# Head blocks written straight into the out-projection's operands, and a wait per block in the in-projection

### Which function is being tuned?

```python
mixed, ctx_tensors = mixer(modulate(rmsnorm(x, g1), sh1, sc1))   # in-projection h @ w_in, then the heads
x = x + gt1 * mixed
...
def merge_heads(o_a, o_b, o_c, o_d, w_out):
    B, L = o_c.shape[:2]
    cat = jnp.concatenate([o_a.reshape(B, L, NA_WIDTH), o_b.reshape(B, L, DIFF_WIDTH), o_c,
                           o_d.reshape(B, L, SWA_WIDTH)], axis=-1)
    return cat @ w_out
```

### What was edited?

The upper and lower parts of three blocks of the first chunk (2 and 3, the B heads, and 7, the second D pair) are written straight into `h_hi` and `h_lo`, counted by two new semaphores `o_dh` and `o_dl`; they are neither stored nor read back. The ring of two buffers is then numbered across layers. SyncE reads blocks 0 and 1 of that chunk while the last heads are being made, and block 6 after the last B store; chunks 1 and 2 are read as before, after the first two units of `w_out`. In the in-projection the wait for `n_lo` (the lower parts of the norm) moves from the first group of a chunk into its loop over the blocks.

```diff
@@ SyncE, end of attention
-            store_out("B", 0, 0)
             reciprocals(NV - 1)
-            for x in range(1, 2 * NCH):
-                store_out("B", x % 2, x // 2)
-            for cc in range(NCH):
-                store_out(JOBS[NJ - 1][0], JOBS[NJ - 1][1], cc)
-
-
-            load_unit(sp, l, NU_IN, w_out_v[l, :, :, 0:UW])
             for s in range(NAO_RING):
-                sp.wait_ge(ao_out[s], (l + 1) * (NAO // NAO_RING) * 32)
+                sp.wait_ge(ao_out[s], ring_total(l, s, STORED_B) * 32)
                 settle(sp)
             sp.wait_ge(pv_done, (l + 1) * STEPS)
             settle(sp)
-            for c, (c0, n) in enumerate(CHUNKS):
-                if c == 1:
-                    load_unit(sp, l, NU_IN + 1, w_out_v[l, :, :, UW:2 * UW])
+
+            def heads_in(c, k0, k1_):
+                c0, n = CHUNKS[c]
+                for part, dst in ((0, h_hi), (1, h_lo)):
+                    sp.dma_start(dst[:, k0:k1_, c0:c0 + n].bitcast(F32), s_o[part, k0 * P:k1_ * P, c0:c0 + n].rearrange(
+                        "(k p) n -> p k n", p=P)).then_inc(o_in[c], 16)
+
+            heads_in(0, 0, 2)
+            for x in range(2, 2 * NCH):
+                store_out("B", x % 2, x // 2)
+            heads_in(0, 6, 7)
+            for cc in range(1, NCH):
+                store_out(JOBS[NJ - 1][0], JOBS[NJ - 1][1], cc)
+
+
+            sp.wait_ge(o_dl, (l + 1) * 3)
+            settle(sp)
+            load_unit(sp, l, NU_IN, w_out_v[l, :, :, 0:UW])
+            load_unit(sp, l, NU_IN + 1, w_out_v[l, :, :, UW:2 * UW])
+            for s in range(NAO_RING):
+                sp.wait_ge(ao_out[s], ring_total(l, s) * 32)
+                settle(sp)
+            for c in range(1, NCH):
                 sp.wait_ge(f_o, l * NCH * 2 + (0, 4, 6)[c])
-                for part, dst in ((0, h_hi), (1, h_lo)):
-                    for k0, k1_ in ((0, 4), (6, 8)):
-                        sp.dma_start(dst[:, k0:k1_, c0:c0 + n].bitcast(F32), s_o[part, k0 * P:k1_ * P, c0:c0 + n].rearrange(
-                            "(k p) n -> p k n", p=P)).then_inc(o_in[c], 16)
+                settle(sp)
+                heads_in(c, 0, 4)
+                heads_in(c, 6, 8)
@@ ScalarE (the second D pair is treated alike, into block KT - 1)
             def upper_sub(x):
                 n = CHUNKS[x // 2][1]
                 act.wait_ge(sn_o, l * 6 + x + 1)
-                upper_out(NAO - NCH * 3 + x, sn_t[x][:, :n], n)
+                if x < 2:
+                    act.activation(h_hi[:, 2 + x, 0:n], sn_t[x][:, :n], ACT.Copy).then_inc(o_dh, 1)
+                    return
+                upper_out(STORED_B + x - 2, sn_t[x][:, :n], n)
@@ VectorE
+            def lower_direct(i, k, src, n):
+
+                dve.wait_ge(o_dh, l * 3 + i + 1)
+                dve.tensor_tensor(h_lo[:, k, 0:n], src, h_hi[:, k, 0:n].bitcast(F32), ALU.subtract).then_inc(o_dl, 1)
@@ TensorE, in-projection, in the loop over k
+                    if u == 0 and g["m"] == 0:
+                        pe.wait_ge(n_lo, (l * 2 * NCH + g["c"]) * KT + k + 1 + CREDIT)
@@ and before the group
-                if g["unit"] == 0 and g["m"] == 0:
-                    pe.wait_ge(n_lo, (l * 2 * NCH + g["c"] + 1) * KT + CREDIT)
@@ TensorE, out-projection
                     pe.wait_ge(o_in[c], (l + 1) * 64)
+                    if c == 0:
+                        pe.wait_ge(o_dl, (l + 1) * 3)
```

More of the change, by code:

```diff
@@ L487, with ring_uses, ring_slot, ring_total @@
 PAIRS = [v for v in range(NV) if JOBS[v * NCH][0] != "B"]
-NAO, NAO_RING = (len(PAIRS) + 2) * NCH, 2
+NAO, NAO_RING = (len(PAIRS) + 2) * NCH - 3, 2
+STORED_B = (len(PAIRS) - 1) * NCH
+def ring_uses(l, idx):
+    return (l * NAO + idx) // NAO_RING
+def ring_slot(l, idx):
+    return (l * NAO + idx) % NAO_RING
+def ring_total(l, s, idx=NAO):
+    return sum(1 for g in range(l * NAO + idx) if g % NAO_RING == s)
 PAIR_OUT_AT = {FIRST_SLOT[(v + 1) * NCH] + 2: v for v in range(NV - 1)}
@@ L809, in trunk @@
     den_in, den_rdy, rden_out, rden_in = sem("den_in"), sem("den_rdy"), sem("rden_out"), sem("rden_in")
+    o_dh, o_dl = sem("o_dh"), sem("o_dl")
     ao_h, ao_l, o_diff = sem("ao_h"), sem("ao_l"), sem("o_diff")
@@ L821, in pair_index @@
     def pair_index(v, c):
-        return (PAIRS.index(v) if v < NV - 1 else NAO // NCH - 1) * NCH + c
+        return PAIRS.index(v) * NCH + c if v < NV - 1 else NAO - NCH + c
     def settle(e):
@@ L1262, in store_out @@
                 i = stored[0]
-                s = i % NAO_RING
+                s = ring_slot(l, i)
                 c0, n = CHUNKS[c]
@@ L1465, in _ @@
             pool.wait_ge(ao_l, (l + 1) * NAO)
+            pool.wait_ge(o_dl, (l + 1) * 3)
             for u in range(NU_OUT):
@@ L1468, in _ @@
                     for s in range(NAO_RING):
-                        pool.wait_ge(ao_out[s], (l + 1) * (NAO // NAO_RING) * 32)
+                        pool.wait_ge(ao_out[s], ring_total(l, s) * 32)
                         settle(pool)
@@ L1690, in upper_out @@
             def upper_out(idx, src, n):
-                s = idx % NAO_RING
-                if idx >= NAO_RING:
-                    act.wait_ge(ao_out[s], l * (NAO // NAO_RING) * 32 + (idx // NAO_RING) * 32)
+                s = ring_slot(l, idx)
+                if ring_uses(l, idx):
+                    act.wait_ge(ao_out[s], ring_uses(l, idx) * 32)
                 act.activation(ao_hi[s][:, :n], src, ACT.Copy).then_inc(ao_h, 1)
@@ L1698, in upper_pair @@
                 act.wait_ge(o_mul, l * NV + v + 1)
+                if v == NV - 1 and c == 0:
+                    act.activation(h_hi[:, KT - 1, c0:c0 + n], o_ad[:, c0:c0 + n], ACT.Copy).then_inc(o_dh, 1)
+                    return
                 upper_out(pair_index(v, c), o_ad[:, c0:c0 + n], n)
@@ L2085, in lower_out @@
                 dve.wait_ge(ao_h, l * NAO + idx + 1)
-                s = idx % NAO_RING
+                s = ring_slot(l, idx)
                 dve.tensor_tensor(ao_lo[s][:, :n], src, ao_hi[s][:, :n].bitcast(F32), ALU.subtract).then_inc(ao_l, 1)
+            def lower_direct(i, k, src, n):
+                dve.wait_ge(o_dh, l * 3 + i + 1)
+                dve.tensor_tensor(h_lo[:, k, 0:n], src, h_hi[:, k, 0:n].bitcast(F32), ALU.subtract).then_inc(o_dl, 1)
             def lower_pair(v, c):
                 c0, n = CHUNKS[c]
+                if v == NV - 1 and c == 0:
+                    lower_direct(2, KT - 1, o_ad[:, c0:c0 + n], n)
+                    return
                 lower_out(pair_index(v, c), o_ad[:, c0:c0 + n], n)
@@ L2166, in _ @@
                                          in1=prob[-1][:, x % 2, :n], op0=ALU.mult, op1=ALU.mult).then_inc(sn_o, 1)
-                lower_out(NAO - NCH * 3 + x, sn_t[x][:, :n], n)
+                if x < 2:
+                    lower_direct(x, 2 + x, sn_t[x][:, :n], n)
+                else:
+                    lower_out(STORED_B + x - 2, sn_t[x][:, :n], n)
             for c in range(NCH):
```

### What does the profiler show before the change?

One profiled execution on the slowest core, in us unless ns is written; L12 is line 12 of the kernel. 1 busy time (PEld: TensorE's weight loads), 2 busy tenths in 40 slices (PEclk: granted clock), 3 DMA queues, 4 the chain that ended last, 5 costly groups with the idle time before them and its releaser, 6 DMA issues. The chain is left out here.

```text
span 3811.0 us, 47904 instructions
## 1 busy us (share of the span) xinstructions
PE 3604.6 (95%) x19082; PEld 2705.1 (71%) x19082; DVE 2051.8 (54%) x3224; ACT 802.9 (21%) x1284; POOL 1150.2 (30%) x728
## 2 busy tenths in 40 slices
PE   6999899889999999999989998988899999999998
PEld 4788433446888888888868963344488888888886
DVE  5223555654666666666573156556536555545455
ACT  3111344451200000000032124544311000000003
POOL 0010589672211111111131128987331111111113
PEclk8999899899999999999999999999999999999998
DMA  6754253335112212212215544234421011011111
GB/s 228 246 178 134 64 138 96 113 110 187 39 50 78 74 44 78 78 39 78 68 55 168 162 128 106 83 106 110 152 87 45 34 45 36 32 45 45 34 34 56
DMA packets 267718, 350.45 MB, mean 92 GB/s; under 512 B 66878, under 2 KB 194064, under 8 KB 267368
## 3 DMA queue, kind: packets, MB, share of 16 engines
q1 hardware_dynamic: 236560, 332.75, 27.9%
q10 hardware_dynamic: 30936, 14.64, 1.8%
HBM read 279.99 MB, written 72.16 MB: 92 GB/s over the span
## 5 line engine op out<-in xcount | busy, mean ns | idle before, releaser
L2371 PE MATMUL bank<-h_hi,w_hi 128*128 128x512 f32 (+1 forms) x2496 | 905.6, 363 | 30.6 <-issue 26.0
L2372 PE MATMUL bank<-h_lo,w_hi 128*128 128x512 f32 (+1 forms) x2496 | 889.7, 356 | 0.0
L2373 PE MATMUL bank<-h_hi,w_lo 128*128 128x512 f32 (+1 forms) x2496 | 889.6, 356 | 0.0
L2189 DVE SCALAR_TENSOR_TENSOR xT<-bank,mods,xT 128x512 f32<-128x512 f32 (+1 forms) x816 | 533.8, 660 | 268.1 <-PE bank L2373 256.4
L2371 PE MATMUL bank<-m_hi,w_hi 128*128 128x512 f32 (+1 forms) x1536 | 555.4, 362 | 18.0 <-DVE xT L2189 17.7
L2371 PEld LDWEIGHTS bank<-h_hi,w_hi 128*128 128x128 f32 x2496 | 476.0, 191 | 112.5 <-issue 43.9
L2373 PE MATMUL bank<-m_hi,w_lo 128*128 128x512 f32 (+1 forms) x1536 | 550.0, 358 | 0.0
L2372 PE MATMUL bank<-m_lo,w_hi 128*128 128x512 f32 (+1 forms) x1536 | 549.3, 358 | 0.0
L2372 PEld LDWEIGHTS bank<-h_lo,w_hi 128*128 128x128 f32 x2496 | 476.3, 191 | 72.1 <-issue 5.3
L2373 PEld LDWEIGHTS bank<-h_hi,w_lo 128*128 128x128 f32 x2496 | 475.6, 191 | 67.1
L920 POOL TENSOR_SCALAR w_hi<-stage 128x2048 fp32r<-128x2048 f32 x90 | 173.5, 1928 | 1050.1 <-issue 526.9
(11 more groups left out here) (210 smaller groups left out, 4092.6 us busy)
## 6 DMA issues: line engine op xcount, KB each, us to landing
stage<-in_w_mlp SPq DMA_DIRECT2D x64, 1024.0 KB, 5.3
nx_w<-in_w_ada SPq DMA_DIRECT2D x16, 1536.0 KB, 9.3
stage<-in_w_in SPq DMA_DIRECT2D x18, 1024.0 KB, 6.3
ada_h<-in_w_ada SPq DMA_DIRECT2D x16, 1024.0 KB, 8.1
rope_t<-in_k_rope SPq DMA_DIRECT2D x28, 512.0 KB, 4.4
rden<-s_rden ACTq DMA_DIRECT2D x28, 320.0 KB, 4.6
ada_w<-in_w_ada SPq DMA_DIRECT2D x4, 2048.0 KB
stage<-in_w_out SPq DMA_DIRECT2D x8, 1024.0 KB, 6.5
```

Of the source, the lines that this page charges most:

```text
L2189: dve.scalar_tensor_tensor(out=x, in0=bank[:, bk, :n], scalar=mods[l][:, gate + k, cd:cd + 1], in1=x, op0=ALU.mult, op1=ALU.add).then_inc( ...
L2371: x = pe.matmul(out, a_hi, b_hi, start=first, stop=False)
L2372: pe.matmul(out, a_hi, b_lo, start=False, stop=False)
L2373: return x, pe.matmul(out, a_lo, b_hi, start=False, stop=last)
```

### What were the times without the change?

| what | value |
|---|---|
| time, median of three | 3809.15 us |
| the profiled execution: its time, its span | 3812.29 us, 3811.0 us |
| TensorE busy | 3604.6 us (95%) |
| VectorE, ScalarE, GpSimd busy | 54%, 21%, 30% |
| TensorE's waits that end in L2371 by "issue" | 26.0 us, 3 times, longest 14.7 us |
| TensorE's wait for `ada_h` loads, 58 to 200 us | 8.4 us, 5 times |
| granted clock, 884.00 to 899.50 us | 1.00, DMA share 0.83 |
| granted clock, 899.50 to 904.60 us | 0.88, DMA share 1.01 |

### Did it help?

Run time stayed within half a per cent, down by 0.21%.

| | median | runs | range |
|---|---|---|---|
| before | 3813.37 us | 18 | 3808.78 to 3828.22 |
| after | 3806.29 us | 18 | 3794.35 to 3812.15 |

The ratio is 0.9979, with a 95% interval from 0.9970 to 0.9988: about 8 us faster, where 19 were forecast. (The forecast started from 3809.15 us, the median of three runs; that of 18 runs is 4.2 us higher.) The profiled execution after took 3807.66 us (span 3806.3).

The account below looks back on a forecast made before the run. It took the kernel as bound by TensorE, busy 95% of the span. Gains of 6 (in-projection), 11.4 (idle time) and 4 (clock) sum to 21.4 us, less 2: 19 us, so 3790 us, range 3782 to 3802.

Parts of the forecast that it names:

- The step that failed: Out-projection of each layer: later weight units are loaded earlier by as much as the start gains and should not bind.
- The rival named: Out-projection: first weight load queues longer on SyncE, next units late, TensorE pauses at lower clock; 6 us more per layer, 3821 us; slower 0.03.
- The in-projection, 6 us: First layer's in-projection: with a wait per block the first matmul group trails VectorE's blocks, ending near 74; about 6 us gained.
- The chain of modulation weight loads: Soon after the first layer's in-projection start: TensorE's 8.4 us wait for late modulation weights should move along; some gain may be lost.
- Idle time, 11.4 us: Start of both layers' out-projections: TensorE's idle time before the first matmul goes, 5.1 + 6.3 us.
- 898.5 forecast: First layer's out-projection: weights, no longer sharing the DMA with the heads, should be ready near 898.5 instead of 899.82.
- The clock, 4 us: Start of both out-projections: granted clock should stay up, 12 and 9 matmuls at 0.43 instead of 0.23 us; some 4 us.
- The deduction of 2 us: Taken off the summed gain of 21.4 us for weights that come late and waits split in eight.

### Why was the prediction wrong?

**Main cause.** The change wins 5.2 us in the first layer and 7.2 in the second around the start of the out-projection (pause and clock together), and TensorE gives all of it back 28 us later, where it pauses 5.5 and 5.7 us for the third unit of the weights and then runs at the lower clock: 7.9 and 6.8 us. With only the out-projection's part of the change in place the kernel took 3814.75 us against 3813.1 before (ratio 1.0001). With the third unit's load moved ahead of 1.5 MB of reads that nobody needed yet, the changed kernel took 3795.66 instead of 3806.29 us, the pauses fell to 1.5 us, and the clock stayed up. From the second weight unit to the end of the last this move won 11.8 us in the two layers together; the same move in the kernel before won 0.6 us there.

**The step that failed** is the sentence that later weight units (those behind the first) are loaded earlier by as much and should not bind. They were not earlier by as much. The third unit was ready 4.6 us sooner (923.9 instead of 928.5 us), and 5.2 us is what the whole kernel was ahead at the start of this stage, so relative to the work before it the unit was not sooner at all; TensorE came to it 10 us sooner. The change had saved 1.5 MB of reads ahead of it, but also put two weight loads back to back in SyncE's queue. The second has to wait until `stage` is free, the reads wait behind it, and the DMA stood at a share of 0.07 for 7 us where it had been at 0.90. After that 4.5 MB stood ahead of the third unit. Closing this hole alone, with the reads of chunk 1 ahead of the second weight load, took the pause from the third unit and put one of 1.3 to 4.7 us at the second; the kernel took 3805.49 us, no better than the changed kernel. The rows for seeing this were in the trace before: `w_lo` of the third unit ended at 928.46 us and its first matmul started at 929.44, so only about 1 us, and what the unit itself came sooner, could be won at the start before this became the end that binds. In the kernel before, the pause at the start of the out-projection hid a second end right behind it.

**The rival named** in the prediction, later units arriving too late with TensorE pausing and at the lower clock, is what happened, at one unit of three. Its price of 6 us a layer was near what was measured, 7.9 and 6.8 us, but it was set on top of the time before; it came out as the loss of the gain at the start.

**The in-projection, 6 us.** The mechanism and the size were right where it acts: the second group starts 6.5 us sooner, and TensorE trails the blocks as forecast. Of that, 1.1 us went at once, as TensorE came to ScalarE's `m_row` too soon (it stands in ScalarE's queue behind the norm of the second chunk). The chain of modulation weight loads did move along: its waits were 8.4 us before and 8.6 after. Alone, this part gave a ratio of 0.9991 (0.9980 to 1.0002), about 3 us of the 8 measured, which is not clear of zero. That it carries the gain of the whole is argued from the out-projection's part being worth nothing alone, whose ratio (0.9989 to 1.0013) leaves 4 to 5 us on either side. The two parts alone add up to some 3 us; where the other 5 come from is not shown, and may be noise.

**Idle time, 11.4 us.** The prediction let all of it go at the start of the two out-projections. It went but for 2.5 and 0.9 us of waiting for the first unit, and came back at the third: 14.6 us in all after. The first unit was ready at 896.8, sooner than the 898.5 forecast, but TensorE was through with its work ahead of it at 894.3.

**The clock, 4 us.** The step that the clock stays up where the pause goes was right: the granted clock is 1.00 from 897 to 920 us, and was 0.62 in the first 7.4 us of the out-projection before. But the fall came after the new pause, 0.57 from 925 to 930 us, so nothing was saved. The Trainium skill, "TensorE: Matmul & The Clock Gate", "Part 1: The HAM clock gate", states that a TensorE left idle falls back to 1.2 GHz and returns to 2.4 GHz under sustained work. The traces agree: the pause of 5.5 us had ten slow matmuls behind it (0.43 us apart, not 0.23), and those of 1.5 us at the same place, with the third unit's load moved ahead, had none.

**The deduction of 2 us** for weights that come late and for waits split in eight was the right term at a seventh of its size: late weights, with the clock, measured 7.9 us in the first layer and 6.8 in the second (matmul set against matmul, from the second weight unit to the end of the last). With it, and with the 1.1 us lost at `m_row`, the forecast terms (6 us in the in-projection, 11.4 of idle time, 4 of the clock) come to 21.4 - 14.7 - 1.1 = 5.6 us; the interval of the measured ratio runs from 4.6 to 11.4 us. Another 4 us of the miss in the time itself is the start: the forecast went from 3809.15 us, three runs, and 18 runs gave 3813.37.

### What carries over to other kernels?

When a wait is taken away, look for what ended just in time behind it: each later input of the same stage whose ready time lies less than the expected gain ahead of its use is the next end, and here the second one stood 1 us away. In an in-order DMA queue, what is wanted first goes first: a load that waits for a buffer holds up all behind it, and large reads for later use belong behind the small load that the next group needs. A pause moved is a pause kept, with its fall of the clock.

### What did the runs show of the hardware?

- The issue of a DMA on SyncE's queue can take longer when the DMA is full: 0.37 us for the read of `h_hi` at 897.45 (1 MB), with the DMA empty, and 3.30 us for one of `h_lo` at 901.48 (0.5 MB in as many rows), with the DMA at a share near 1. The queue then holds up the next issue too. Not every issue there is slow: the one at 907.36 took 0.47 us.
- Issued at 907.88 behind 4.5 MB, the third weight unit (1 MB) was taken up by GpSimd at 918.63, over 10 us later; the first, issued at 885.30 with the DMA at a share of 0.66 from there on, at 892.55, 7.3 us later. The Trainium skill, "DMA: Bandwidth & Descriptors", "Issuing engines are not separate DMA queues", states that all transfers run on the same 16 DMA engines and interleave, whichever engine started them. By that, another issuing queue would not make the bytes ahead of the unit pass sooner; no run here tried it.
- In the out-projection a pause of 2.50 us had no slow matmuls behind it (the clock was 1.00 from 897 to 903 us), but one of 2.38 us at the same place in another run, with chunk 1's reads moved ahead of the second weight unit, had eight (0.74 from 897 to 903 us), and one of 3.08 us had seven. So the length of the last pause alone does not tell.
- VectorE made `w_lo` of the first two weight units in 2.29 us each, and that of the third in 3.34 us, with a GpSimd operation on `sq_sum` running from 920.50 to 921.76 beside it. It is the same in the kernel before (2.29, 2.29 and 3.38). No run took the GpSimd operation away, so that it is the cause is not shown.
